# Scaling the decay factors on ScalarE, one-step query convolution and a new step order in a hybrid attention/DeltaNet block

**Profile.** How to read it: one execution, slowest core, us unless ns; L and a number is a source line. 1 busy time by engine, 2 the same in 40 slices (tenths; PEclk the granted TensorE clock), 3 DMA queues, 4 the chain that set the end, 5 groups by cost and what they waited for, 6 DMA issues and landing times.

```text
span 395.6 us, 7331 instructions; the slowest of 8 cores (392.1 to 395.6 us)
## 1 busy us (share of the span) xinstructions
PE 368.8 (93%) x2861; PEld 279.8 (71%) x2861; DVE 206.3 (52%) x454; ACT 166.1 (42%) x429; POOL 25.1 (6%) x34
## 2 busy tenths in 40 slices
PE   6669999999999899998999999999999999999972
PEld 5659999779999889896989466664566663334641
DVE  2875459636778999999454333445164140000003
ACT  3467589779585422244455345744100002111000
POOL 0113000140303000000000000020011000000000
PEclk9567999999999989998799999999999999999998
DMA  6951315213134333328997699999999999999981
GB/s 181 322 175 47 108 64 189 69 53 108 55 108 161 109 104 107 108 69 221 307 320 231 198 305 321 333 297 329 263 330 319 341 330 326 297 348 330 338 261 30
DMA packets 24481, 84.16 MB, mean 213 GB/s; under 512 B 2816, under 2 KB 3712, under 8 KB 24448
## 3 DMA queue, kind: packets, MB, share of 16 engines
q1 hardware_dynamic: 24288, 83.57, 65.4%
q10 hardware_dynamic: 160, 0.13, 0.1%
HBM read 83.42 MB, written 0.26 MB: 212 GB/s over the span
## 4 chain that ended last, share of the span: by engine, by line
PE 65%; DVE 20%; DMA 7%; ACT 3%; issue 3%; SPq 1%; DVEq 0%; ACTq 0%
PE ps L1069 24%; PE ps L989 13%; PE ps L1249 9%; DMA more_h<-in_wstream 5%; DVE cacc L1863 4%; DVE lane_x L2027 3%; DMA xin<-in_xseq 3%; DVE lane_tmp L2024 2%; PE ps L1228 2%; DVE lane_n L2015 2%; PE ps L1184 2%; PE ps L1034 2%; PE ps L1082 2%; PE ps L1097 1%; DVE U L1912 1%
## 5 line engine op out<-in xcount | busy, mean ns | idle before, releaser
L989 PE MATMUL ps<-hT,whi 128*128 128x264 f32 x512 | 102.2, 298 | 0.0
L989 PEld LDWEIGHTS ps<-hT,whi 128*128 128x128 f32 x512 | 82.2, 196 | 1.1 <-issue 0.8
L989 PE MATMUL ps<-hT,low_wst 128*128 128x264 f32 x256 | 74.6, 291 | 0.0
L989 PEld LDWEIGHTS ps<-hT,low_wst 128*128 128x128 f32 x256 | 49.7, 194 | 0.0
L1863 DVE SCALAR_TENSOR_TENSOR cacc<-cbuf,col,cacc 128x528 f32<-128x528 f32 x48 | 36.8, 768 | 6.1 <-ACT cacc L1469 4.6
L1838 DVE TENSOR_TENSOR low_wst<-wst,whi 128x1024 fp32r<-128x1024 f32 x16 | 19.9, 1247 | 15.5 <-ACT whi L1398 15.3
L1579 ACT ACTIVATE stage<-ps 128x512 f32<-128x512 f32 (+1 forms) x13 | 7.1, 544 | 48.0 <-PE ps L1069 47.9
L1462 ACT ACTIVATE cbuf<-ps,col 128x264 f32<-128x264 f32 x26 | 12.4, 477 | 30.8 <-PE ps L989 30.8
L2072 DVE TENSOR_TENSOR hid<-sgate,ps 128x256 f32<-128x256 f32 (+1 forms) x6 | 2.4, 399 | 42.8 <-ACT sgate L1595 42.8
L1034 PE MATMUL ps<-tail,wst 128*128 128x68 f32 (+1 forms) x80 | 15.2, 331 | 4.0 <-DMA wst<-in_wstream 3.4
L1398 ACT ACTIVATE whi<-wst 128x1024 fp32r<-128x1024 f32 x17 | 17.8, 1055 | 1.4 <-PE ps L1020 1.4
(11 more groups left out here) (347 smaller groups left out, 704.9 us busy)
## 6 DMA issues: line engine op xcount, KB each, us to landing
wst<-in_wstream SPq DMA_DIRECT2D x45, 512.0 KB, 6.5
more_h<-in_wstream SPq DMA_DIRECT2D x32, 512.0 KB, 11.9
more_kv<-in_wstream SPq DMA_DIRECT2D x22, 512.0 KB, 10.5
more_u<-in_wstream SPq DMA_DIRECT2D x11, 512.0 KB, 10.4
more_work<-in_wstream SPq DMA_DIRECT2D x10, 512.0 KB, 16.6
more_kdec<-in_wstream SPq DMA_DIRECT2D x8, 512.0 KB, 8.6
more_att<-in_wstream SPq DMA_DIRECT2D x6, 512.0 KB, 13.5
more_xd<-in_wstream SPq DMA_DIRECT2D x4, 512.0 KB, 14.7
```

What stands on the lines that cost most here:

```text
L989: mm = nc.tensor.matmul(dst, w, v[:, k, at:at + n], start=start and m == 0, stop=stop and m == 2)
```

**Old kernel.**

| | us |
|---|---|
| median of 3 runs | 398.58 (398.54 to 399.16) |
| profiled execution, its own time | 397.46 |
| its span, slowest core | 395.6 |
| PE busy (matmuls) | 368.8 (93%) |
| PEld busy (weight loads) | 279.8 (71%) |
| DVE busy | 206.3 (52%) |
| ACT busy | 166.1 (42%) |
| POOL busy | 25.1 (6%) |
| bytes moved by DMA | 84.16 MB |

**Task.**

```python
qkv = jax.nn.silu(_causal_depthwise_conv(qkv, conv_w)).astype(jnp.float32)   # 4 taps
...
kb = kc * bc[..., None]
lmat = jnp.where(strict, jnp.einsum('bhnid,bhnjd->bhnij', kb, kc) * decay, 0.0)
amat = lmat + jnp.eye(CHUNK, dtype=jnp.float32)
rhs = jnp.concatenate([vc * bc[..., None], kb * jnp.exp(g)[..., None]], axis=-1)
sol = lax.linalg.triangular_solve(amat, rhs, left_side=True, lower=True, unit_diagonal=True)
...
def step(s, xs):
    q_i, k_i, u_i, w_i, a_i, gl = xs
    v_new = u_i - jnp.einsum('bhcd,bhde->bhce', w_i, s)
    o = jnp.einsum('bhcd,bhde->bhce', q_i, s) + jnp.einsum('bhij,bhje->bhie', a_i, v_new)
    s = s * gl[..., None, None] + jnp.einsum('bhcd,bhce->bhde', k_i, v_new)
    return s, o
```

**Change tried.** For seven of the ten (chunk, group) pairs (`G_BY` "A") ScalarE multiplies the decay factors in place by `rho`, and VectorE then multiplies all four heads by the PSUM bank in one operation; the other three stay as four operations. The query convolution of the eight heads, eight steps of four operations, becomes one step of seven operations over all heads, placed behind all column tiles of the filler. The string `ORDER` and the order of the input steps are new, some input statistics, normalisations and taps change engines, and the numbers of TensorE operations that fill waits at two places (`BUSY_O`, `BUSY_Y`, used by `keep_busy`) are set to 0. Slots of the early places share their landing semaphores with those of `work`.

```diff
-STATS_BY = "DDDA"
-XHAT_BY = "ADDA"
-TAP_BY = "AADDDAAAAAAAAAAA"
-TRI_BY = "ADDDDDDDDD"
+STATS_BY = "DDDD"
+XHAT_BY = "DDDA"
+TAP_BY = "AAADDDAADAAAAAAD"
+G_BY = "AADAADAAAD"
+TRI_BY = "ADADDDDDDD"
...
-BUSY_O, BUSY_Y, BUSY_MERGED, BUSY_MIX, BUSY_NORM = 12, 4, 0, 6, 8
+BUSY_O, BUSY_Y, BUSY_MERGED, BUSY_MIX, BUSY_NORM = 0, 0, 0, 6, 8
...
-        if b >= B_GQ:
-            cols.append(("qconv", b - B_GQ))
-        if b == B_GROUPS - 1:
-            cols += [("qsilu",), ("hs",)]
+    cols += [("qconv",), ("qsilu",), ("hs",)]
...
+HOME |= {s: WORK_START + i for i, s in enumerate(OTHERS)}
...
+                elif kind == "g":
+                    if G_BY[2 * n + g] == "A":
+                        act.wait_ge(rho_ready[g], 1)
+                        if n:
+                            act.wait_ge(lower_zero, n + (n == LAST))
+                        else:
+                            wait_taken(act, "d", 0, g)
+                        for j in range(4):
+                            head = 4 * g + j
+                            part = products(n, g, c)[:, j, :]
+                            ins = nc.scalar.activation(part, part, ACT.Copy, scale=rho[:c, n, head:head + 1])
+                        ins.then_inc(u_scaled, 1)
...
                     wait_filled(dve, *key)
-                    for j in range(4):
-                        ins = nc.vector.scalar_tensor_tensor(out=products_[:, j, :], in0=bank4(key, c, c)[:, j, :],
-                                                             scalar=rho[:c, n, 4 * g + j:4 * g + j + 1],
-                                                             in1=products_[:, j, :], op0=ALU.mult, op1=ALU.mult)
-                    take(ins, *key)
+                    if G_BY[2 * n + g] == "A":
+                        dve.wait_ge(u_scaled, SCALED_RANK[n, g] + 1)
+                        take(tt(products_, bank4(key, c, c), products_, ALU.mult), *key)
+                    else:
+                        for j in range(4):
+                            ins = nc.vector.scalar_tensor_tensor(out=products_[:, j, :], in0=bank4(key, c, c)[:, j, :],
+                                                                 scalar=rho[:c, n, 4 * g + j:4 * g + j + 1],
+                                                                 in1=products_[:, j, :], op0=ALU.mult, op1=ALU.mult)
+                        take(ins, *key)
...
-            def convolve_query(head):
-
-                wait_taken(dve, "col", B_GQ + head)
-                acc = q_own[:, head, :]
+            def convolve_queries():
+
+                for head in range(GH):
+                    wait_taken(dve, "col", B_GQ + head)
+                tmp = hs[:].rearrange("p (h t) -> p h t", t=OWN)
                 for i in range(CONV_K):
-                    at = COL_QCONV + GH * i + head
-                    tap, src = col[:, at:at + 1], q_cols[:, head, i + 1:i + 1 + OWN]
+                    at = COL_QCONV + GH * i
+                    tap = col[:, at:at + GH].unsqueeze(2).to_broadcast([P, GH, OWN])
+                    src = q_cols[:, :, i + 1:i + 1 + OWN]
                     if i == 0:
-                        ins = nc.vector.tensor_scalar(acc, src, tap, None, ALU.mult)
-                    else:
-                        ins = nc.vector.scalar_tensor_tensor(out=acc, in0=src, scalar=tap, in1=acc,
-                                                             op0=ALU.mult, op1=ALU.add)
+                        tell(nc.vector.tensor_tensor(q_own[:], src, tap, ALU.mult), q_step, 1)
+                        continue
+                    tell(nc.vector.tensor_tensor(tmp, src, tap, ALU.mult), q_step, 2 * i)
+                    ins = nc.vector.tensor_tensor(q_own[:], q_own[:], tmp, ALU.add)
```

The beginnings of the two `ORDER` strings, old and new:

```diff
-ORDER = "m4 f m f m f m f m3 f m f m f2 m3 f m4 f3 m2 f m3 f m f2 m f m f2 m f m f2 m4 f m f m14 f m6 c2 m c m3 c m2 c2
+ORDER = "m6 f3 m f m2 f m f3 m f2 m2 f m f m6 f2 m2 f m f4 m f m f m f5 m2 f m3 f2 m f m f m22 c m2 c m f c m c m c3 m c
```

More of the change, by code:

```diff
@@ L131 @@
 FOLD_LAG = 2
-BUSY_O, BUSY_Y, BUSY_MERGED, BUSY_MIX, BUSY_NORM = 12, 4, 0, 6, 8
-INPUT = "s0 s1 x0 t0z30 a01 a00 x1 s2 t1 a10 a11 h1 h0 x2 t2z1 s4 a20z1 l1 a21z4 m0z2 h2 w0 m1 l2 w1 x4 t4 a40 h4 l4 s3 l0 w2 x3 p00 p01 w3 t3 a31 a30 b0 h3 p10 p11 c00 C l3 I c10 w4 b1"
+BUSY_O, BUSY_Y, BUSY_MERGED, BUSY_MIX, BUSY_NORM = 0, 0, 0, 6, 8
+INPUT = "s0z4 x0 s1 t0z30 a01 x1 s2 t1 a00 a10 a11 x2 h1 t2z1 h0 s4z1 a20z1 l1 a21z4 m0z2 h2 w0 m1 l2z2 w1 x4z1 t4 a40 h4 l4 s3 l0 w2 p00 w3 p01 x3 t3 a31 a30 b0 p10 h3 C l3 c00 p11 c10 b1 w4 I"
 INPUT_KINDS = {"s": "stats", "x": "xhat", "t": "turn", "a": "affine", "h": "hi", "l": "lo", "m": "metamix",
@@ L269, in late_steps @@
     return todo + [("mix", LN2), ("norm2", 0), ("norm2", 1)]
-ORDER = "m4 f m f m f m f m3 f m f m f2 m3 f m4 f3 m2 f m3 f m f2 m f m f2 m f m f2 m4 f m f m14 f m6 c2 m c m3 c m2 c2 m2 c3 m i m2 c5 m2 f m5 c3 m i c m2 f2 m2 f i2 f m i f i c m i m3 c m2 c f i c f m i m c i4 m2 c i c m c m c f c2 m i m c m c m f m c m f c2 i4 c m2 f m2 c m c m f i m2 c i m f m2 i c2 i c f t i c i m2 f m c i m3 c m t c i c2 m i c f i2 f t m2 i c m2 f i c m2 t c i f c m i f c2 m f m i f i m i m2 c m f i f5 t f m i2 m f m i m f i f c f2 t i f2 i f2 c i2 f t c m f i f m c m i m f2 c f i f3 c m i f2 c i m f m f i c m i c i t m f c f m c f i m i2 c f m f m t c m2 c f2 i f3 m c i c f2 m t c m i c2 m f2 i c t i m2 i t c f i f c f3 c2 f2 c f3 i3 t2 f5 t2 m2 t m2 t m t m2 t f m f3 m5 f m4 i m3 i m f3 m f3 m2 f6 i m4 f3 m2 f m3 f3 m2 f i f2 m f4 m2 f3 m4 f m f3 m f m f m f3 m2 f m f5 m2 f3 m f5 m f7 m2 f2 m f3 m3 f5 m f m f m f2"
+ORDER = "m6 f3 m f m2 f m f3 m f2 m2 f m f m6 f2 m2 f m f4 m f m f m f5 m2 f m3 f2 m f m f m22 c m2 c m f c m c m c3 m c m2 i m c m2 f m5 c5 m f2 m c3 f m i c m2 f m f i2 m i f i c m i m f m2 c m2 i c i2 m i m i f m i2 c3 m c m3 i c m c m c2 m i c f i m c m c i m c2 i m c m3 c i f m c m i c m2 c m c i m c f m c i t f i m c m i m c m i f m2 t m c4 f i m i c f t i m2 f i m2 i f m t c2 i2 m f c i c2 m f m2 f c m2 i f m i c t f i f4 m i f3 i f m i2 c i m f m f2 c i m f2 i f t2 f i f2 i f2 i f i m2 c f i f m2 i f c f i m f m c i m f c f2 c2 f i f m t f i c3 f2 i c i m2 i m f m f t c f i f m f c f m2 f c i f i m f4 i f m t c f3 c i m c f c t f2 i m2 f2 t f2 c f c f c2 f i c f2 i f t i f i2 t f2 i f2 t m2 t3 m3 t m2 t f2 m13 f m f3 m f2 m2 f m8 i f2 m3 f m f i f3 m f2 m f m3 f2 m f m f3 m3 f m f2 m f m f4 m f m f2 m f3 m f m f3 m f2 m f m f7 m f6 m f m2 f2 m"
 def plan():
@@ L308 @@
 ZWIDE = 224
+SCALED = [step[2:] for step in STEPS if step[:2] == ("delta", "g") and G_BY[2 * step[2] + step[3]] == "A"]
+SCALED_RANK = {chunk: rank for rank, chunk in enumerate(SCALED)}
 FIRST_TURN = next(step[1] for step in STEPS if step[0] == "turn")
@@ L397 @@
 KV_START = {n: start for name, n, start, _, _ in REGIONS if name == "kv"}
+WORK_START = next(start for name, _, start, _, _ in REGIONS if name == "work")
+OTHERS = [start for name, _, start, _, _ in REGIONS if name in EARLY_PLACES and name not in ("early_k", "early_v")]
 HOME = {s: s for s in range(SLOTS)} | {RAW + i: KV_START[i % (NCH - 1) + 1] + i // (NCH - 1) for i in range(2 * (NCH - 1))}
+HOME |= {s: WORK_START + i for i, s in enumerate(OTHERS)}
 LANDINGS = {b: sum(HOME[SLOT[a]] == HOME[SLOT[b]] for a in WANTED[:n + 1]) for n, b in enumerate(WANTED)}
@@ L720, in build @@
         q_step = sem("q_step")
+        rho_ready = [sem(f"rho_ready{g}") for g in range(2)]
+        u_scaled = sem("u_scaled")
         q_conv = sem("q_conv")
@@ L1679, in _ @@
                 elif what == "qsilu":
-                    act.wait_ge(q_conv, GH)
+                    act.wait_ge(q_conv, 1)
                     nc.scalar.activation(q_own[:], q_own[:], ACT.Silu).then_inc(q_ready, 1)
@@ L2008, in key_norms @@
                 step(nc.vector.reciprocal(rk2[:, :, hs], kss[:, :, hs]))
-                step(nc.vector.tensor_tensor(rho[:, :, hs], rk2[:, :, hs], beta[:, :, hs], ALU.mult))
+                tell(nc.vector.tensor_tensor(rho[:, :, hs], rk2[:, :, hs], beta[:, :, hs], ALU.mult), rho_ready[g], 1)
                 step(nc.vector.tensor_tensor(rho_dec[:, :, hs], rho[:, :, hs], eg[:, :, 1, hs], ALU.mult))
@@ L2032, in scatter_lanes @@
                 tell(nc.vector.transpose(XT32[:].rearrange("p n t -> p t n"), lane_x[:]), scattered, 1)
-            def convolve_query(head):
-                wait_taken(dve, "col", B_GQ + head)
-                acc = q_own[:, head, :]
+            def convolve_queries():
+                for head in range(GH):
+                    wait_taken(dve, "col", B_GQ + head)
+                tmp = hs[:].rearrange("p (h t) -> p h t", t=OWN)
                 for i in range(CONV_K):
-                    at = COL_QCONV + GH * i + head
-                    tap, src = col[:, at:at + 1], q_cols[:, head, i + 1:i + 1 + OWN]
+                    at = COL_QCONV + GH * i
+                    tap = col[:, at:at + GH].unsqueeze(2).to_broadcast([P, GH, OWN])
+                    src = q_cols[:, :, i + 1:i + 1 + OWN]
                     if i == 0:
```

(12 more changed lines are left out.)

**Effect.** Faster: a run takes 0.66% less time than it did.

The kernel with the change took 397.57 us (median of 9 runs, 394.47 to 439.16) beside 399.32 us for the kernel before. The ratio is 0.9934, with a 95% interval of 0.9909 to 0.9959: 0.7% faster.

A forecast was written before the change was run, and what follows sets the result against it. It took VectorE as busiest behind a dense TensorE, with the weight stream as the other limit. Half of some 6 us saved on VectorE arrives: 398.6 - 3 = 395.6 us, 8 times in 10 between 391.0 and 401.5 us.

The forecast's parts named there:

- The time: Whole kernel: 395.6 us, 8 times in 10 between 391.0 and 401.5 us; faster 0.60, within 0.2% 0.12, slower 0.28.
- half of the 6 us saved on VectorE arrive: At the kernel's end: half of some 6 us saved on VectorE shows in the time, 398.6 - 3 = 395.6 us.
- The prices of the VectorE operations: VectorE: four-head product 1.38 us becomes about 0.68 us; query convolution 9.1 us becomes seven operations, 4.8 us.
- Some 6 us less on VectorE: VectorE sum: 3.5 us from scaled products, 4.3 us from query convolution, 1.5 us back for two taps.
- A shorter VectorE stretch first turns into TensorE filler that has to be done later.: At 140 to 180 us, interleaved projections keep TensorE dense; only its holes, 1.1, 1.95 and 0.7 us, can be won.
- The new order ends the recurrent chain with about as many filler steps between as before.: Recurrent chain: filler steps stay about as many, so half of the 6 us is expected at the end.
- TensorE's holes and the clock "may get some back": Three stretches shown: a better fed TensorE may regain some of 1.1, 1.95, 0.7 us holes and clocks 0.91, 0.74.
- The stream of weights bounds the end: Before the final matmuls, a 17.9 us transfer: starting late work earlier helps only as far as buffers come free earlier.
- The way to the other side: In-order ScalarE: scaling waiting for key norms delays evictions, filler, buffers and weight stream: 402 us; slower overall 0.28.

**Why the prediction was right, and where it was not.**

The measured outcome, 397.57 us beside 399.32 us before, is the sum of two larger effects, and the forecast met the sum without either of them. First, the new order of steps and the cheaper VectorE operations together take 7.6 us off a typical core (395.2 to 387.6 us in the first pair of profiles; 395.3 to 391.1 us on a second chip, where more cores lost clock). Neither does it alone: the new operations with the old order, input order and filling took 1.0019 of the time before (0.9998 to 1.0039), the new order with the old operations 1.0057 (1.0021 to 1.0093), and in both the middle core was no faster than before. Which of the parts that went along (order, input order, filling dropped; scaling, query step, engines of taps and statistics) carries how much was not separated.

Second, one to five cores run at half of the clock for some 10 us behind a wait of 0.74 us of TensorE in the attention, at about 260 us, and the slowest core is the metric. In the first profile core 6 ran at 0.53 of the clock from 260 to 270 us and ended at 393.1 us, core 0 at 1.00 and at 387.2 us. With the change as it is, the loss costs a core 4.7 to 4.8 us. With eight multiplications put into that wait, no core lost the clock there, and the kernel took 0.9923 (0.9892 to 0.9953) of the time before on its chip; the change as it is took 0.9934 and 0.9981 on two others. Over all profiled executions with this order, 13 of 32 cores lost the clock there with the wait as it is, and 0 of 16 with it filled. That this wait takes the clock is shown by these counts; what filling it is worth in time is not shown as clearly.

- **The time (forecast 395.6 us, faster with a chance of 0.60).** The kernel took 397.57 us, 0.9934 of before, which on the 398.58 us given before is 396.0 us. Direction and size came out, partly by luck: "half of the 6 us saved on VectorE arrive" was not the way, and on the second chip the gain was 0.2%, not clear of noise.
- **The prices of the VectorE operations (0.68 us for 512 columns, 4.8 us for the query step).** Right: 0.692 us and 4.8 us.
- **Some 6 us less on VectorE.** Too much: its busy time fell by 2.6 us (206.3 to 203.7). Statistics and a normalisation moved onto it too, 2.3 us that were left out of the sum. In the stretch where it is dense nothing was saved: the stretch with the triangular inverse took 53.6 us, 52.1 before, since the whole query step now lies in it.
- **"A shorter VectorE stretch first turns into TensorE filler that has to be done later."** The run with the operations alone fits it: with the old order that stretch took 48.1 us, but TensorE was idle for 2.6 of 10 us at its end (0.6 on the median core before), the chain behind it took 106.7 in place of 104.5 us, and nothing was won. The query step had come to stand in the chain in that run, so this is not the only reading.
- **"The new order ends the recurrent chain with about as many filler steps between as before."** This is the step that failed. Between the end of the inverse and the first output step the chain holds 33 filler blocks in place of 48: all 15 column blocks that stood in it are now ahead of it, and 7 group blocks besides. TensorE's work between 135 and 185 us rose from 44.4 to 48.2 us on core 2 (45.2 to 48.2 on the median core), and the chain up to the last chunk's output fell from 104.5 to 100.4 us. Between the last output steps there were six blocks and now there are none, as the string names seven filler steps more than exist; this leaves TensorE a wait of 5.4 us at the end of the recurrence.
- **TensorE's holes and the clock "may get some back".** Right in the stretches shown: 0.91 to 1.00 at 140 to 160 us, 0.74 to 0.81 at 180 to 200 us. Missed was that the order opens new waits later: behind the one at 257 us the clock falls on some cores, in the one at 290 us on all.
- **The stream of weights bounds the end, so starting early helps only if buffers come free earlier.** This fits as a condition, and it was met: the main queue moved 10.2 MB in place of 9.3 MB between 140 and 200 us (medians), and the last blocks no longer arrive one by one (2.7 us of the gain, from the first to the last of the final sums).
- **The way to the other side (ScalarE's scaling holds up evictions, 402 us).** It did not come out so: ScalarE was busy 2.9 us more, not 7, as other work moved off it, and the inverse's stretch began only 0.8 us later. Yet the wait of 0.74 us is of this kind in small: ScalarE, in its order, scales the last chunk's values for 2.2 us before it copies the probabilities that TensorE waits for.

**What to carry to other kernels.**

When a merged order is changed, count for each kind of work what it places before and after each bound, rather than comparing the lengths of the strings. Here an engine that was made cheaper gave nothing without the moved filler, and the moved filler nothing without the cheaper engine: test such a pair both apart and together. Where the time is that of the slowest of eight cores, look at every core's span and clock: a wait of under 1 us that costs nothing on most cores can cost one of them 5 us of clock. Fill it with real work, or with filling that is measured against the wait: 40 multiplications, 9.2 us in a wait of 5.4 us, kept the clock and made the stretch up to the merged gates 1.6 us longer.

**What the runs showed of the hardware.**

A wait of TensorE of 0.74 us in the attention was followed on some cores by a fall to 0.50 of the clock, the 1.2 GHz level, on others by none, in the same program and execution. On core 6 of the first profile the wait ended at 258.3 us, and the clock was at 0.50 from some 2 us later until 270.8 us, some 10 us in all; the other cores that lost it lost as much. Which cores it hits changes: one of eight in the first trace, five of eight in another. The wait of 5.4 us brought a fall on every core, which begins before the wait is over (0.50 from 292 to 298 us on core 0, where the wait lasts from 288.3 to 293.7 us). The Trainium skill, page "TensorE: Matmul & The Clock Gate", section "HAM oscillation — how this bites in real kernels", tells of waits between bursts of matmuls that bring the clock down to half. By that rule, the long wait's fall is the expected one, and the trace agrees.

Filling with multiplications of the identity was dearer than assumed: one call is two instructions of 0.115 us each (80 in 9.2 us). Even the short filling has a price: of the cores with an equally short low stretch at 190 us, those with it needed 100.7 us from the end of the inverse to the last chunk's output, those without 99.4 to 99.5 us.
